# Group norm of a chunked recurrence: four plain products of each tile go from Pool to VectorE

**Profiler page.** How to read it: one execution, slowest core, us unless ns; L and a number is a source line. 1 busy time by engine, 2 the same in 40 slices (tenths; PEclk the granted TensorE clock), 3 DMA queues, 4 the chain that set the end, 5 groups by cost and what they waited for, 6 DMA issues and landing times.

```text
span 2686.6 us, 39865 instructions
## 1 busy us (share of the span) xinstructions
PE 2446.0 (91%) x17160; PEld 1923.1 (72%) x17160; DVE 1105.9 (41%) x1816; ACT 803.8 (30%) x1478; POOL 399.0 (15%) x373
## 2 busy tenths in 40 slices
PE   6999999999999999998898868876989999999997
PEld 5777778876564487865676657765878888888885
DVE  5325541212232235125446554555454344444435
ACT  4224432312322224135422324332341212121221
POOL 1200011111001200000013323441220101010003
PEclk8999999999999999989987979997999999999998
DMA  4111021222003342100011110002321111111103
GB/s 152 39 48 56 24 71 46 68 84 83 1 9 108 97 139 86 40 1 1 27 63 32 38 66 4 4 4 82 139 95 47 55 48 55 40 55 46 49 24 125
DMA packets 108815, 151.14 MB, mean 56 GB/s; under 512 B 13632, under 2 KB 70208, under 8 KB 108384
## 3 DMA queue, kind: packets, MB, share of 16 engines
q1 hardware_dynamic: 101264, 121.33, 14.1%
q0 software_dynamic: 7376, 27.27, 2.6%
HBM read 121.32 MB, written 27.26 MB: 55 GB/s over the span
## 4 chain that ended last, share of the span: by engine, by line
PE 78%; DVE 10%; ACT 5%; issue 4%; DMA 2%; POOL 1%; SPq 0%; DVEq 0%; POOLq 0%; ACTq 0%
PE PS L101 73%; PE PS L104 5%; DVE R L71 2%; ACT W L98 1%; DVE A L63 1%; DVE Wr L63 1%; DVE RAWS L63 1%; ACT Wr L97 1%; DVE W L76 1%; DMA RAWS<-w_in 1%; DVE R L63 1%; ACT W L97 1%; POOL A L63 1%; DMA R<-x 1%; DVE W L63 1%
## 5 line engine op out<-in xcount | busy, mean ns | idle before, releaser
L101 PE MATMUL PS<-Wr,Ar 128*128 128x512 f32 (+2 forms) x3072 | 716.0, 390 | 36.0 <-DVE Wr L63 30.3
L101 PEld LDWEIGHTS PS<-Wr,Ar 128*128 128x128 f32 x3072 | 566.7, 191 | 155.8 <-DVE Wr L63 33.6
L101 PE MATMUL PS<-Ar,Wr 128*128 128x512 f32 (+1 forms) x2592 | 611.3, 397 | 5.2 <-DVE Ar L63 5.2
L101 PEld LDWEIGHTS PS<-Ar,Wr 128*128 128x128 f32 (+1 forms) x2592 | 494.8, 191 | 114.7 <-DVE Ar L63 5.5
L63 DVE TENSOR_TENSOR Wr<-RAWS,Wr 128x1024 fp32r<-128x1024 f32 (+2 forms) x150 | 200.1, 1339 | 441.5 <-ACT Wr L97 441.4
L101 PE MATMUL PS<-Wr,Rr 128*128 128x512 f32 x1536 | 350.6, 389 | 0.0
L101 PEld LDWEIGHTS PS<-Wr,Rr 128*128 128x128 f32 x1536 | 288.4, 188 | 59.8
L97 ACT ACTIVATE Wr<-RAWS 128x1024 fp32r<-128x1024 f32 (+2 forms) x150 | 154.5, 1036 | 330.6 <-PE PS L101 285.3
L63 DVE TENSOR_TENSOR R<-PS,R 128x512 f32<-128x512 f32 x256 | 171.2, 688 | 131.3 <-PE PS L101 131.3
L101 PE MATMUL PS<-R 64*64 64x64 f32 (+6 forms) x1568 | 165.4, 334 | 22.1 <-DVE R L63 15.9
L101 PE MATMUL PS<-A 64*64 64x64 f32 (+2 forms) x4192 | 155.1, 235 | 29.9 <-DVE A L63 15.2
(11 more groups left out here) (125 smaller groups left out, 2113.9 us busy)
## 6 DMA issues: line engine op xcount, KB each, us to landing
RAWS<-w_in SPq DMA_DIRECT2D x36, 512.0 KB, 3.6
RAWS<-w_ffn_up SPq DMA_DIRECT2D x32, 512.0 KB, 4.0
RAWS<-w_ffn_down SPq DMA_DIRECT2D x32, 512.0 KB, 3.3
RAWS<-w_in_first SPq DMA_DIRECT2D x25, 512.0 KB, 3.7
weights_kept<-C POOLq DMA_DIRECT2D x32, 256.0 KB, 2.3
RAWS<-w_out SPq DMA_DIRECT2D x16, 512.0 KB, 6.5
C<-weights_kept SPq DMA_DIRECT2D x32, 256.0 KB, 2.6
x_kept<-R POOLq DMA_DIRECT2D x16, 512.0 KB, 2.9
```

The source lines that it names most:

```text
L101: return self.e.matmul(out, l, r, start=start, stop=stop) if self.e else self.none
```

**Starting point.**

- median of 3 runs: 2693.44 us (2689.1 to 2698.27)
- profiled execution, its own time: 2688.54 us
- its span: 2686.6 us
- busy: TensorE (PE): 2446.0 us, 91%
- busy: VectorE (DVE): 1105.9 us, 41%
- busy: ScalarE (ACT): 803.8 us, 30%
- busy: Pool: 399.0 us, 15%

**Reference program.**

```python
def _rwkv7_scan(r, w, k, v, kk, b):
    def step(state, inp):
        r_t, w_t, k_t, v_t, kk_t, b_t = inp
        sa = jnp.einsum('bhij,bhj->bhi', state, kk_t)
        state = (state * w_t[:, :, None, :]
                 - sa[..., None] * b_t[:, :, None, :]
                 + v_t[..., None] * k_t[:, :, None, :])
        y = jnp.einsum('bhij,bhj->bhi', state, r_t)
        return state, y
...
    y = _rwkv7_scan(rh, wh, kh, vh, kk, kk * ah)
    mean = jnp.mean(y, axis=-1, keepdims=True)
    var = jnp.mean(jnp.square(y - mean), axis=-1, keepdims=True)
    yn = ((y - mean) * lax.rsqrt(var + GN_EPS)).reshape(B, S, D_RWKV)
    yn = yn * gn_w.astype(f32) + gn_b.astype(f32)
    bonus = jnp.sum(rh * kh * r_k.astype(f32), axis=-1, keepdims=True) * vh
    out = (yn + bonus.reshape(B, S, D_RWKV)) * g
```

**Patch.**

`norm_fast` is renamed `norm_products`, and VectorE calls it for every tile in the places where it did so for tile 7; Pool's `norm` is empty, so that Pool makes nothing but the masks. The semaphores `gn_pool` and `gn_last` become one, `gn_prod`.

```diff
             def norm(t):
...
                 dve.tt(y3, y3, bc(s1, 64), ALU.subtract).then_inc(*gn_dve("less", t))
-                if t == 7:
-                    norm_fast(dve, t, 0)
-                yield
-                yield
-                dve.wait_ge(*(gn_last if t == 7 else gn_pool)["sq", t])
+                norm_products(dve, t, 0)
+                yield
+                yield
+                dve.wait_ge(*gn_prod["sq", t])
                 dve.red(s2, y2, ALU.add).then_inc(*gn_dve("sum2", t))
...
                 dve.tt(y3, y3, bc(s2, 64), ALU.mult).then_inc(*gn_dve("norm", t))
-                if t == 7:
-                    norm_fast(dve, t, 1)
+                norm_products(dve, t, 1)
                 dve.wait_ge(*load["vt", t // 2])
                 dve.tt(y2, VT[:, t, :].rearrange("p (h d) -> p h d", h=8), bc(bon[:, 8 * t:8 * t + 8], 64), ALU.mult).then_inc(*gn_dve("bonus", t))
-                if t == 7:
-                    norm_fast(dve, t, 2)
-                yield
-                yield
-                yield
-                wait_all(dve, [(gn_last if t == 7 else gn_pool)["all", t], mm_done["gate_up", t]] + ([tr_done["mr", t - 1, 0]] if t else []))
+                norm_products(dve, t, 2)
+                yield
+                yield
+                yield
+                wait_all(dve, [gn_prod["all", t], mm_done["gate_up", t]] + ([tr_done["mr", t - 1, 0]] if t else []))
                 dve.tt(Y3, YB, Bk[6], ALU.mult).then_inc(*gn_dve("out", t))
...
-        def norm_fast(e, t, part):
-
-            fast = gn_last if t == 7 else gn_pool
+        def norm_products(e, t, part):
+
+            fast = gn_prod
             if part == 0:
                 wait_all(e, [gn_dve["less", t]] + ([gn_dve["out", t - 1]] if t else []))
                 e.tt(Y2, YB, YB, ALU.mult).then_inc(*fast("sq", t))
             elif part == 1:
                 wait_all(e, [gn_dve["norm", t], load["gn_w"], load["gn_b"]])
                 e.tt(YB, YB, GW, ALU.mult).then_inc(*fast("w", t))
                 e.wait_ge(*fast["w", t])
                 e.tt(YB, YB, GB, ALU.add).then_inc(*fast("b", t))
             else:
                 wait_all(e, [fast["b", t], gn_dve["bonus", t]])
                 e.tt(YB, YB, Y2, ALU.add).then_inc(*fast("all", t))
...
             def norm(t):
-                yield
-                if t < 7:
-                    norm_fast(po, t, 0)
-                yield
-                yield
-                yield
-                if t < 7:
-                    norm_fast(po, t, 1)
-                    norm_fast(po, t, 2)
-                yield
-                yield
-                yield
+                return iter(())
```

More of the change, by code:

```diff
@@ L398, in program @@
         ch_pe, ch_dve, ch_out = signal("ch_pe"), signal("ch_dve"), signal("ch_out")
-        gn_dve, gn_act, gn_pool, gn_last = signal("gn_dve"), signal("gn_act"), signal("gn_pool"), signal("gn_last")
+        gn_dve, gn_act, gn_prod = signal("gn_dve"), signal("gn_act"), signal("gn_prod")
         m_hi, m_lo, added, added_last, relu_out, squared, u_hi, u_lo = (
```

**Predicted.** TensorE and VectorE taking turns in the chunked recurrence bound the kernel; VectorE's added products cost 16 to 19 us over seven turns, 1 us comes back, giving 2710 us, 8 times in 10 between 2702 and 2719; slower 0.89.

**After the run.** New time over old: 1.0135, so slower.

| | before | after |
|---|---|---|
| median of 6 runs | 2693.82 us (2687.47 to 2699.76) | 2729.48 us (2722.18 to 2739.64) |
| ratio | | 1.0135, 95% interval 1.0118 to 1.0151 |
| span of the profiled execution | 2686.6 us | 2737.8 us |
| busy: TensorE | 2446.0 us | 2476.7 us |
| busy: VectorE | 1105.9 us | 1125.6 us |

The change made the kernel 1.35% slower, 36 us, about twice the forecast of 17 us. The profiled execution after is the slowest of its six, 10 us above the median, so its stretches are read for where the time went and the medians for how much.

What follows compares the result with a forecast made beforehand.

Steps and rivals of the forecast that it cites:

- VectorE has no free time in either place: Behind the norm's subtraction and around the bonus product, four moved products lengthen each turn 2.4 to 2.8 us, 16 to 19 in seven.
- More idle may also lower TensorE's clock, some us the other way: In the chunked recurrence, more TensorE idle may lower its clock and cost some us, against the 1 us counted as coming back.
- What Pool no longer does gives VectorE's small scalings about 1 us back: VectorE's small scalings take 0.65 us against a like reciprocal's 0.20; 6 us in all, mostly beside masks that stay; 1 counted.
- the suspicion that Pool's work holds up the small scalings: VectorE's small scalings, 0.65 us where a reciprocal of the same size takes 0.20, are perhaps held up by Pool's work.
- Pool's masks may start a little earlier, to no use: Pool, relieved of its products, may start its masks a little earlier; this frees no wait of TensorE, so no gain.
- The end on the other side, 2694 us: VectorE's products fill time the later subtraction would have waited anyway, small scalings regain all 6 us; faster 0.03, same 0.08.

Runs made afterwards that it cites:

- run 10: Not a run number: the words are "a run 10 us slower than the median", the changed kernel's profiled execution; its median is 2729.48 us.

**Why the prediction was wrong.**

The main cause, shown: moving the four products to VectorE cost 36 us. Of these, 19 to 25 are VectorE's longer work ahead of TensorE, and 11 to 17 are TensorE's lower granted clock behind the two waits for VectorE that the change made longer in each turn of the loop. When TensorE was given 17 products per turn that nobody reads, in those two waits, and VectorE's work and order were left as changed, the kernel took 2710.2 instead of 2729.5 us, 1.0071 (1.0048 to 1.0095) of the time before against 1.0135, and the granted clock of the recurrence went from 0.78 back to 0.90, where it was 0.89 before the change. The split is a range because the kernel before also ran 6 us faster with its first wait filled: measured from it as it was, the filled change costs 19 us (13 to 26 by the interval), measured from it with that wait filled, 25.

- *VectorE has no free time in either place, so four products of 0.61 to 0.69 us per turn, 16 to 19 us in seven turns, go straight into the time.* Right in mechanism, too small in size. The first of TensorE's two waits, ahead of 32 products, grew from 2.72 to 3.44 us, the second, ahead of four transposes, from 0.19 to 3.61. In turns at the full clock, the piece from the first wait to the second took 9.06 us before and 12.39 with VectorE's work as changed, and the piece from the four transposes ahead of the first wait to its end 7.32 and 8.05. That is 4.05 us a turn where 2.4 to 2.8 were forecast; 1.06 of it is the hold told below. That 19 us, the lower end of the measured range, meets the forecast's 16 to 19 is in part luck: the kernel with both waits filled had also shed a dip of the clock that the kernel before has. The square alone cost 6.5 us, the three others alone 25 us. One detail was misread: what ends the first wait is VectorE's masked product ahead of the subtraction (1742.60 + 0.68 = 1743.28, and TensorE starts at 1743.34), but the square stands ahead of that too.

- *More idle may also lower TensorE's clock, some us the other way.* This is the term that failed: it was set off against 1 us that comes back, and was 11 to 17. The profile before had shown the price: in it the 10 us of a turn that held the first wait were already at 0.83 of the clock and those beside it at 1.00, and the piece behind that wait took about 1.5 us longer in four turns of five than in the one at the full clock. After the change a turn read 0.63, 0.84 and 0.67. In the profiled executions, over the five turns that have both waits, the clock cost 6.5 us more than before behind the first wait (74.3 against 51.3 us, less 5 x 3.3 us of VectorE's) and 8 us more behind the second (68.3 against 60.2 us, where VectorE got nothing). A part is hidden: a wait of 1.55 us that stands between the two before is gone in four of the five turns after, because TensorE comes to it later. By medians, filling the first wait alone gave back 10 us, but 6 in the kernel before as well; filling the second alone gave 7, not clear of noise. With the square alone moved, the first wait was as long as in the changed kernel (3.5 us) and the time only 6.5 us up: no single wait made the loss. The Trainium skill, page "TensorE: Matmul & The Clock Gate", section "Part 1: The HAM clock gate", says that the array runs at 1.2 or 2.4 GHz by how busy it has been of late; the traces agree, with products of one form at 1.15 and 1.97 us and the clock back once the waits held work.

- *What Pool no longer does gives VectorE's small scalings about 1 us back.* Three sizes were missed, and in VectorE's busy time they nearly cancel. The small scalings (128x8) fell from 9.4 to 7.0 us for 16 in the changed kernel's profile, and not at all with the waits filled. The state's scaling (128x256, both inputs in SBUF) fell from 10.0 to 6.8 us for its 16. The bonus product, which has both inputs in SBUF and stands between the moved ones, rose: in the changed kernel it starts while Pool makes a mask and takes 1.75 instead of 0.69 us, 5.3 us in all. VectorE's and Pool's lines of one turn of the changed kernel:

```profile
1740.33 0.91 DVE L68 TENSOR_SCALAR C<-C 128x8 f32<-128x8 f32 x1
...
1750.68 0.17 DVE L68 TENSOR_SCALAR C<-C 128x8 f32<-128x8 f32 x1
...
1755.27 1.75 DVE L63 TENSOR_TENSOR RAWS<-A,C 128x512 f32<-128x512 f32 x1
```

```profile
1737.48 3.72 POOL L63 TENSOR_TENSOR A<-A,C 128x512 f32<-128x512 f32 x3 [5.93 <-DVE A L63]
...
1754.96 1.51 POOL L63 TENSOR_TENSOR A<-A,C 128x512 f32<-128x512 f32 x1 [2.78 <-PE PS L101]
```

The small scaling at 1740.33 ends at 1741.24, with Pool's masks (1741.20), and its like at 1750.68, with Pool idle, takes 0.17 us. The bonus product starts 0.31 us after a mask and ends 0.55 us behind it. So the suspicion that Pool's work holds up the small scalings was right, and its other face was not seen. *Pool's masks may start a little earlier, to no use* was a step that failed too: before, this mask queued behind Pool's own products and started 4.5 us after the bonus product had (1736.08 against 1731.59); now Pool is free when TensorE releases it, two moved products hold the bonus product back, and the two meet. Putting the bonus product ahead of gain and shift only let the mask hold one of those, and the kernel took 2734.4 us.

- *The end on the other side, 2694 us, would need VectorE's products to fill time in which TensorE's next step would have waited anyway.* They did not; both waits grew.

Still open: how the loss of the median run, 36 us, divides within the turn, and so what each wait made of it; the one profile after is from a run 10 us slower than the median. That the clock fell does not hang on that run: the mean granted clock of the span was 0.942 to 0.949 in all six runs after, and 0.949 to 0.957 in the runs of the kernel before that stood beside the experiments.

**What to carry to other kernels.**

Where TensorE and another engine take turns, price a longer wait twice: once by the length of the operations put into it, and once by TensorE's granted clock behind it, read from rows of the same work at both levels. Moving plain products from a slow engine that nobody waits for to a fast one that TensorE waits for was a loss here even though the products got shorter (Pool 1.04 to 1.66 us, VectorE 0.69 us). Look for dips of the clock in the profile before: here it already dipped behind one wait, and 20 us more work of VectorE cost 36 us. And ask what an engine that is relieved will now start beside: Pool's mask, no longer late, held a VectorE product that nobody had touched.

**What the runs showed of the hardware that was not expected.**

Products that nobody reads made the kernel faster: 10 products of the identity per turn took the kernel before to 0.9978 of its time (0.9963 to 0.9993), and 17 per turn took the changed one from 2729.5 to 2710.2 us. In the kernel before, the clock dipped behind four of five waits of 2.72 us, to 0.84 to 0.86 over the next 10.4 to 10.6 us; with those waits filled down to 0.3 us it dipped behind none.

VectorE was held until about the end of Pool's operation, not slowed in proportion: the same 128x8 scaling took 0.17 us with Pool idle and 0.91 us when it met a mask, ending with it, and a 128x512 product with both inputs in SBUF took 1.75 instead of 0.69 us. A product with one input in PSUM took its usual 0.68 us in the middle of three masks of the changed kernel (1737.48 to 1741.20 us):

```profile
1739.02 0.68 DVE L63 TENSOR_TENSOR W<-PS,W 64x512 f32<-64x512 f32 x1 [1.61 <-PE PS L101]
```

The Trainium skill, page "SBUF — State Buffer", section "Who interferes with whom", says that a VectorE instruction with two SBUF inputs, or one in a 2-port mode, contends with Pool for a port and that the one that comes second waits in full. The 1.75 us agree nearly: the product ended 0.55 us behind the mask, where alone it takes 0.69. The mask beside it also took 1.51 instead of 1.27 us, though it had started first, which that sentence does not say.
